# A decoder step with routed experts: the gather and the scatter of each group of three expert items are dealt out between weight pieces, and the last scatter is split in two

**Trace summary.** How to read it: one execution, slowest core, us unless ns; L and a number is a source line. 1 busy time by engine, 2 the same in 40 slices (tenths; PEclk the granted TensorE clock), 3 DMA queues, 4 the chain that set the end, 5 groups by cost and what they waited for, 6 DMA issues and landing times.

```text
span 1908.0 us, 30795 instructions
## 1 busy us (share of the span) xinstructions
PE 1808.2 (95%) x12287; PEld 1648.4 (86%) x12287; DVE 1290.4 (68%) x1836; ACT 1060.4 (56%) x1709; POOL 367.7 (19%) x334
## 2 busy tenths in 40 slices
PE   7999989999899998999999999799899999989997
PEld 6999979997799998999989987688788888878886
DVE  4764776542556567655855533698879978978986
ACT  4445445443545454445445534377667866766775
POOL 4970332000000007932231000040012003000000
PEclk9999989999899998999979999899999999999999
DMA  7554345547655453553446367379959978986994
GB/s 296 177 172 163 122 141 182 200 170 288 226 175 193 168 207 126 191 180 134 144 124 248 134 248 292 121 267 355 358 212 350 370 259 298 363 330 228 355 363 167
DMA packets 73603, 434.07 MB, mean 227 GB/s; under 512 B 8373, under 2 KB 13045, under 8 KB 33013
## 3 DMA queue, kind: packets, MB, share of 16 engines
q1 hardware_dynamic: 71332, 425.19, 61.8%
q0 software_dynamic: 2128, 6.92, 1.0%
HBM read 407.59 MB, written 24.48 MB: 226 GB/s over the span
## 4 chain that ended last, share of the span: by engine, by line
PE 81%; DVE 10%; DMA 5%; ACT 2%; issue 1%; SPq 0%; DVEq 0%; ACTq 0%
PE ps L1134 16%; PE ps L576 14%; PE ps L577 14%; PE ps L578 13%; PE ps L1160 8%; DVE wL L301 3%; DMA ring<-x_down_dram 2%; PE ps L1117 2%; PE ps L556 2%; DVE stream L1886 2%; PE ps L816 1%; DMA ring<-x_gu_dram 1%; PE ps L1172 1%; DVE proj L1943 1%; PE ps L797 1%; ACT wH L295 1%
## 5 line engine op out<-in xcount | busy, mean ns | idle before, releaser
L301 DVE TENSOR_TENSOR wL<-ring,wH 128x1024 fp32r<-128x1024 f32 (+1 forms) x704 | 834.4, 1216 | 383.6 <-ACT wH L295 379.2
L295 ACT ACTIVATE wH<-ring 128x1024 fp32r<-128x1024 f32 (+1 forms) x704 | 709.1, 1026 | 280.2 <-PE ps L578 117.6
L576 PE MATMUL ps<-hH,wH 128*128 128x264 f32 x1376 | 400.7, 291 | 14.3 <-DVE hL L1669 7.8
L577 PE MATMUL ps<-hL,wH 128*128 128x264 f32 x1376 | 392.5, 285 | 0.0
L578 PE MATMUL ps<-hH,wL 128*128 128x264 f32 x1376 | 392.0, 285 | 0.0
L1134 PE MATMUL ps<-wH,projR 128*128 128x512 f32 (+1 forms) x1152 | 294.0, 377 | 0.3 <-ACT wH L295 0.3
L576 PEld LDWEIGHTS ps<-hH,wH 128*128 128x128 f32 x1376 | 261.1, 190 | 23.0 <-issue 19.0
L577 PEld LDWEIGHTS ps<-hL,wH 128*128 128x128 f32 x1376 | 261.7, 190 | 0.6
L578 PEld LDWEIGHTS ps<-hH,wL 128*128 128x128 f32 x1376 | 260.5, 189 | 0.0
L576 PE MATMUL ps<-projR,wH 128*128 128x264 f32 (+1 forms) x816 | 239.0, 293 | 15.8 <-DVE projR L2041 7.1
L1134 PEld LDWEIGHTS ps<-wH,projR 128*128 128x128 f32 x1152 | 211.0, 188 | 35.9 <-issue 1.4
(11 more groups left out here) (365 smaller groups left out, 2394.6 us busy)
## 6 DMA issues: line engine op xcount, KB each, us to landing
ring<-x_gu_dram SPq DMA_DIRECT2D x96, 1024.0 KB, 7.1
ring<-x_down_dram SPq DMA_DIRECT2D x60, 1024.0 KB, 7.0
ring<-w_in_dram SPq DMA_DIRECT2D x56, 1024.0 KB, 4.9
ring<-x_gu_dram SPq DMA_DIRECT2D x48, 768.0 KB, 5.7
ring<-w_gu_dram SPq DMA_DIRECT2D x22, 1024.0 KB, 4.9
stream<-states_dram SPq DMA_DIRECT2D x32, 512.0 KB, 4.2
ring<-w_out_dram SPq DMA_DIRECT2D x16, 1024.0 KB, 4.9
o_states_dram<-stream SPq DMA_DIRECT2D x32, 512.0 KB, 4.4
```

Of the source, the lines that this page charges most:

```text
L295: act.activation(wH[:, buf * PIECE:buf * PIECE + n], slot(s, half * n, n), ACT.Copy).then_inc(hi_ready, 1)
L301: dve.tensor_tensor(wL[:, buf * PIECE:buf * PIECE + n], slot(s, half * n, n), f32(wH[:, buf * PIECE:buf * PIECE + n]), ALU.subtract).then_ ...
L576: pe.matmul(dst, wh, high(k0 + k), start=k0 + k == 0, stop=False)
L577: pe.matmul(dst, wh, low(k0 + k), start=False, stop=False)
```

**Starting point.**

| what | value |
|---|---|
| median of three runs | 1915.89 us |
| the profiled execution, its own time | 1909.86 us |
| its span in the profile | 1908.0 us |
| TensorE matmuls, busy | 1808.2 us, 95% |
| VectorE busy | 1290.4 us, 68% |
| ScalarE busy | 1060.4 us, 56% |
| GpSimd busy | 367.7 us, 19% |
| mean TensorE clock granted | 0.972 of full speed |
| mean DMA rate | 227 GB/s |

**Computes.**

```python
D_MODEL, N_EXPERTS, TOP_K, D_EXPERT = 1024, 8, 2, 1408

def moe_swiglu(h, w_router, w_gate, w_up, w_down):
    logits = jnp.einsum('bld,de->ble', h, w_router).astype(jnp.float32)
    top_val, top_idx = lax.top_k(logits, TOP_K)
    gate = jax.nn.softmax(top_val, axis=-1)
    combine = jnp.einsum('blk,blke->ble', gate, jax.nn.one_hot(top_idx, N_EXPERTS, dtype=jnp.float32)).astype(h.dtype)
    out = jnp.zeros_like(h)
    for e in range(N_EXPERTS):
        act = jax.nn.silu(h @ w_gate[e]) * (h @ w_up[e])
        out = out + combine[..., e:e + 1] * (act @ w_down[e])
    return out
...
x = x + ffn(rmsnorm(x, lp['norm_ffn']))
```

**Patch.** On TensorE `gather` and `scatter` now do one of their 8 column tiles per call. A gather's tile follows each of the first 8 down pieces of a group's third item; a scatter's tile follows each gate-and-up piece of chunk 1 of the next item. The transposes of chunks 0 and 1 (`turn_chunk`) move from the end of the following chunk to its fourth piece. Of the last group, the first two items are scattered during the last item's down pieces, and only the last item after it. The PSUM banks of both are chosen anew, two in turn. The queues of ScalarE and VectorE follow piece by piece.

```diff
+JOBS = [tuple(range(GROUP * g, GROUP * g + GROUP)) for g in range(GROUPS - 1)] + [(ITEMS - 3, ITEMS - 2), (ITEMS - 1,)]
...
         def gather_bank(g, k):
-            free = (CHUNKS * GROUP * g + (g == 0)) % 2
-            return (6, 7, free, 2 + free)[k % 4]
+            if g == 0:
+                return (6, 7, 1, 3)[k % 4]
+            return (7, CHUNKS * GROUP * g % 2)[k % 2]
+
+        def scatter_bank(job, k):
+            return ((4, 5) if len(JOBS[job]) == GROUP else (7, CHUNKS * ITEMS % 2))[k % 2]
...
 # TensorE
-                gather(0)
+                for k in range(KT):
+                    gather(0, k)
                 slot_sums(0)
                 for i in range(ITEMS):
+                    g = i // GROUP
                     for c_ in range(CHUNKS):
                         for k in range(KT):
                             gate_up(i, c_, k)
-                        if c_ == 0 and i and i % GROUP == 0:
-                            scatter(i // GROUP - 1)
-                        if c_:
-                            turn_chunk(CHUNKS * i + c_ - 1)
-                    if i % GROUP == GROUP - 1 and i < ITEMS - 1:
-                        gather(i // GROUP + 1)
-                        slot_sums(i // GROUP + 1)
+                            if c_ == 1 and i and i % GROUP == 0:
+                                scatter(g - 1, k)
+                            if c_ and k == 3:
+                                turn_chunk(CHUNKS * i + c_ - 1)
                     for f in range(F_TILES):
                         if f == 5:
                             turn_chunk(CHUNKS * i + 2)
                         down(i, f)
-                scatter(GROUPS - 1)
+                        if i == ITEMS - 1 and f < KT:
+                            scatter(len(JOBS) - 2, f)
+                        elif i % GROUP == GROUP - 1 and f < KT:
+                            gather(g + 1, f)
+                        elif i % GROUP == GROUP - 1 and i < ITEMS - 1 and f == KT:
+                            slot_sums(g + 1)
+                for k in range(KT):
+                    scatter(len(JOBS) - 1, k)
+                    if k >= 2:
+                        norm_part((l + 1) * NORMS, k - 2, hT)
...
 # VectorE (ScalarE's queue alike: gather_high, silu, turned_high)
                 for p in range(N_ITEM_PIECES):
                     i, j = divmod(p, ITEM_PIECES)
+                    f = j - GU_ITEM - 1
                     if p + AHEAD < N_ITEM_PIECES:
                         split_low(dve, r, *item_piece((p + AHEAD) % ITEM_PIECES))
+                    if i and i % GROUP == 0 and KT < j <= 2 * KT:
+                        add_job(i // GROUP - 1, j - KT - 1)
                     if j == 0 and i:
                         out_low(i - 1)
-                    elif j == KT:
-                        if i and i % GROUP == 0:
-                            add_group(i // GROUP - 1)
-                        multiply(i, 0)
-                    elif j == 2 * KT:
-                        multiply(i, 1)
-                        turned_low(i, 0)
-                    elif j == 3 * KT:
-                        multiply(i, 2)
-                        turned_low(i, 1)
-                        if i % GROUP == GROUP - 1 and i < ITEMS - 1:
-                            gather_low(i // GROUP + 1)
-                            slots_taken(i // GROUP + 1)
+                    elif j in (KT, 2 * KT, 3 * KT):
+                        multiply(i, j // KT - 1)
+                    elif j in (KT + 4, 2 * KT + 4):
+                        turned_low(i, j // KT - 1)
                     elif j == 3 * KT + 5:
                         turned_low(i, 2)
+                    if i == ITEMS - 1 and 0 <= f < KT:
+                        add_job(len(JOBS) - 2, f)
+                    elif i % GROUP == GROUP - 1 and 0 <= f < KT:
+                        gather_low(i // GROUP + 1, f)
+                    elif i % GROUP == GROUP - 1 and i < ITEMS - 1 and f == KT + 1:
+                        slots_taken(i // GROUP + 1)
```

More of the change, by code:

```diff
@@ L1107, in slot_sums, with gather @@
                     ins.then_inc(slots_mm, 1)
[L1109 to L1118, removed]
+                def gather(g, k):
+                    if k == 0:
+                        pe.wait_ge(place, g + 1)
+                        pe.wait_ge(rt_dve, TOK_LOW[2])
+                    b = gather_bank(g, k)
+                    take_bank(b, gx_lo, g * KT + k + 1)
+                    for n_, tt in enumerate((0, 0, 1, 1, 2)):
+                        ins = pe.matmul(bank(b, 0, SPAN), token_part(n_)[:, k * P:(k + 1) * P], place_part(tt), start=n_ == 0, stop=n_ == 4)
+                    ins.then_inc(gx, 1)
                 def gate_up(i, c_, k):
@@ L1161, in down, with scatter @@
                     ins.then_inc(piece_done, 1)
[L1163 to L1175, removed]
-                gather(0)
+                def scatter(job, k):
+                    items = JOBS[job]
+                    if k == 0:
+                        pe.wait_ge(out_lo, items[-1] + 1)
+                        pe.wait_ge(back, items[-1] // GROUP + 1)
+                    b = scatter_bank(job, k)
+                    take_bank(b, m_add, job * KT + k + 1)
+                    for i in items:
+                        m = i % GROUP
+                        for part in range(2):
+                            ins = pe.matmul(bank(b, 0, NT), outs(m, part)[:, k * P:(k + 1) * P], back_part(m), start=(i, part) == (items[0], 0), stop=(i, part) == (items[-1], 1))
+                    ins.then_inc(m_scat, 1)
+                for k in range(KT):
+                    gather(0, k)
                 slot_sums(0)
                 for i in range(ITEMS):
+                    g = i // GROUP
                     for c_ in range(CHUNKS):
@@ L1589, in _, with gather_high @@
                 QM = Q0 + piece_of["ffn"]
[L1591 to L1595, removed]
+                def gather_high(g, k):
+                    act.wait_ge(gx, g * KT + k + 1)
+                    act.activation(xg(0, k), bank(gather_bank(g, k), 0, SPAN), ACT.Copy).then_inc(gx_hi, 1)
                 def silu(i, c_):
@@ L1620, in out_high @@
                     ins.then_inc(out_hi, 1)
-                gather_high(0)
+                for k in range(KT):
+                    gather_high(0, k)
                 for p in range(N_ITEM_PIECES):
                     i, j = divmod(p, ITEM_PIECES)
+                    f = j - GU_ITEM - 1
                     if p + AHEAD < N_ITEM_PIECES:
@@ L1628, in _ @@
                         out_high(i - 1)
-                    elif j == KT:
-                        silu(i, 0)
-                    elif j == 2 * KT:
-                        silu(i, 1)
-                        turned_high(i, 0)
-                    elif j == 3 * KT:
-                        silu(i, 2)
-                        turned_high(i, 1)
-                        if i % GROUP == GROUP - 1 and i < ITEMS - 1:
-                            gather_high(i // GROUP + 1)
+                    elif j in (KT, 2 * KT, 3 * KT):
+                        silu(i, j // KT - 1)
+                    elif j in (KT + 4, 2 * KT + 4):
+                        turned_high(i, j // KT - 1)
                     elif j == 3 * KT + 5:
                         turned_high(i, 2)
+                    if i % GROUP == GROUP - 1 and i < ITEMS - 1 and 0 <= f < KT:
+                        gather_high(i // GROUP + 1, f)
                 act.preload_act_table_set("natural_log_exp_and_others")
@@ L1643, in _ @@
                 for j in range(KT):
-                    act.wait_ge(m_add, (GROUPS - 1) * KT + j + 1)
+                    act.wait_ge(m_add, (len(JOBS) - 1) * KT + j + 1)
                     square(j, xT, hT)
@@ L2157, in slots_taken, with gather_low @@
                     dve.sem_inc(slots_in, 1)
[L2159 to L2163, removed]
+                def gather_low(g, k):
+                    dve.wait_ge(gx_hi, g * KT + k + 1)
+                    dve.tensor_tensor(xg(1, k), bank(gather_bank(g, k), 0, SPAN), f32(xg(0, k)), ALU.subtract).then_inc(gx_lo, 1)
                 def multiply(i, c_):
@@ L2187, in out_low, with add_job @@
                     ins.then_inc(out_lo, 1)
[L2189 to L2195, removed]
+                def add_job(job, k):
+                    dve.wait_ge(m_scat, job * KT + k + 1)
+                    dve.tensor_tensor(tile(xT, k), bank(scatter_bank(job, k), 0, NT), tile(xT, k), ALU.add).then_inc(m_add, 1)
+                for k in range(KT):
+                    gather_low(0, k)
                 slots_taken(0)
@@ L2205, in _ @@
                     i, j = divmod(p, ITEM_PIECES)
+                    f = j - GU_ITEM - 1
                     if p + AHEAD < N_ITEM_PIECES:
                         split_low(dve, r, *item_piece((p + AHEAD) % ITEM_PIECES))
+                    if i and i % GROUP == 0 and KT < j <= 2 * KT:
+                        add_job(i // GROUP - 1, j - KT - 1)
                     if j == 0 and i:
```

(24 more changed lines are left out.)

**Forecast.** TensorE was taken to bound the experts' stage, so gains could come only from waits and clock: 12 + 5 + 5 = 22 us off 1915.9 us gives 1894 us, with 1884 to 1908 us to hold 8 times in 10.

**Effect.** The change takes 1890.17 us, the median of four runs (1886.83 to 1892.92), against 1917.39 us for the kernel before in the same comparison. The two medians differ by 27 us. The profiled execution took 1890.83 us, with a span of 1889.0 us.

What follows compares the result with a forecast made beforehand.

Steps and rivals of the forecast that it cites:

- The first term, the waits: Ahead of the three later gathers, TensorE's 15.6 us of waits for VectorE's turned low part fall to about 3: 12 us saved.
- The second term, the clock: In the three later gathers, full clock instead of 0.81 cuts 40 matmuls from 8.83 to about 7.1 us: 5 us saved.
- The third term, the scatters: Three scatters, each holding TensorE 7.6 us for 5.8 us of work by columns, save 1.8 us each: 5 us.
- The last scatter: Splitting it moves matmuls into an item where TensorE is just as full, so nothing was counted for it.
- DMA taking half of the gain back: Main rival, in the experts' stage: a late block now stops a down piece directly; half the gain lost gives 1905 us.
- The way to end slower: 48 dealt tiles each wait 0.8 us for ScalarE and VectorE: 38 us against 22, giving 1932 us; over 1% slower: 0.08.

**Why the prediction held, and where it was off.**

The forecast was 1894 us (1884 to 1908) from 1915.9 us; the kernel took 1890.2 us, 27 us less by the medians and 24 us less by the ratio of the runs (19 to 30), against the 22 us forecast. Direction and mechanism held.

**The main cause** is that a wait in a fixed place is gone. The weights arrive in blocks of two pieces, and each piece is split by ScalarE and VectorE into a high and a low part before TensorE uses it. Before the change TensorE did the whole gather of the next group (the matmuls that collect its tokens) right behind a group's last gate-and-up chunk. The gather's first matmul needed the PSUM bank (PSUM is the memory that matmuls write to) that held the turned, that is transposed, chunk 1, and VectorE read that bank only after it had split both pieces of a weight block that landed late. TensorE stood there for 15.6 us in three waits of 4.5 to 6.1 us, and the three gathers then ran at a granted clock of 0.77 to 0.81, 8.8 to 9.2 us each. After the change TensorE's waits ahead of a gather sum to 0.7 us. The wait is cured in two ways, and either is enough. With only the transposes moved four pieces into the next chunk, and nothing dealt out, the kernel is 15 us faster (ratio 0.992, interval 0.9893 to 0.9948). With everything dealt out and the transposes left late it is 28 us faster (0.9854, interval 0.9821 to 0.9888). In the profiled executions the stage and the tail together were 18.7 us shorter in the first, 24.4 us in the second and 22.1 us in the change. In the first the bank is free before the late block comes. In the second TensorE does a down piece that is already split, and then one gather tile at a time, into banks that do not hold the turned chunk 1; the new banks and the dealing were not tried apart, so their shares stay open.

**The first term, the waits,** was put at 12 us saved with 3 us left over. The trace shows 14.9 us saved (15.6 less 0.7). The forecast named the split of a late piece as what stood ahead in the queue; that was half of it. When the turned part was moved ahead of the second piece's split alone, the wait only fell from 15.6 to 9.3 us and the kernel gained 6 us (2 to 10), because the first piece of the same block stood one step earlier. What has to be passed is the whole block.

**The second term, the clock,** was put at 5 us. The gathers' tiles now take 0.87 to 0.89 us for 5 matmuls at clock 1.00, about 7.0 us a gather, and the 26.8 us of three gathers (8.83, 8.81 and 9.18) became about 21, so 5.8 us. The clock belongs to the wait: with the waits cut to about 3 us it was still 0.82 and the second group's gather took 8.70 us; with only the transposes early, where the gather halts for 0.5 us, it was 1.00. The Trainium skill, "TensorE: Matmul & The Clock Gate", section "HAM oscillation — how this bites in real kernels", describes a kernel whose waits on DMA for the next slice of an operand make each stretch behind them start at the low clock; this case's trace agrees, with 0.77 to 0.81 behind the waits and 1.00 without them.

**The third term, the scatters,** was put at 5 us: each held TensorE for 7.6 us, of which 5.8 us are work by its columns. The dealt tiles take 8 x 0.74 = 5.9 us, so 4.9 us for three. With only the scatters dealt out the kernel gained 7 us (2 to 11).

**The last scatter,** of which two thirds moved into the last item's down pieces, was counted as nothing. The 32 matmuls that moved cost about 3.9 us at the 0.123 us of a scatter matmul, since TensorE had no idle time in the last item to hide them in (before the change it was busy for 46.76 of the last 46.79 us of the stage), and the first of their tiles waited 0.9 us. The tail shortened from 21.7 to 19.6 us, by 2.1 us and not by 3.9 us. What was left in it ran at a granted clock of 0.50 over a stretch of 6.1 us (a wait of 0.5 us within it), where before only the first 3.9 us of the scatter were slowed, at a mean of 0.59; by these clocks I estimate that 1.4 of the missing 1.8 us are this (half of 6.1 us, less 41% of 3.9 us). By this count the split costs 2.7 us, and yet the kernel with the last scatter whole was no faster: it took 1891.3 us against 1890.2 us, with ratios to before of 0.9894 and 0.9873 (20 and 24 us gained, intervals 16 to 25 and 19 to 30). What this part is worth stays open.

Added up from the traces the three terms give 14.9 + 5.8 + 4.9 = 25.6 us. Against them stand 3.9 us less 2.1 us for the last scatter, and 1.3 us of new waits (0.9 us at the moved scatter tile, 0.6 us ahead of down pieces, and 0.5 instead of 0.7 us at weight pieces). That makes 22.5 us; the two profiled executions differ by 20.0 us in the stage and 2.1 us in the tail. So it is in part luck that the forecast's 22 us stands so close to the 22.1 us of the traces: its terms were 3.6 us too small in sum, and about as much that it had not counted went back.

**The rivals** did not come. DMA taking half of the gain back (1905 us) was possible, since its share had been 0.97 in a dense stretch. But the waits at weight pieces were 0.5 us in sum, against 0.7 us before, and the stage's rate rose only from 317 to 327 GB/s. The same 327 GB/s came with whole gathers and early transposes, so evening the load did not cause the 15 us that this kernel gained. The way to end slower, each dealt tile waiting 0.8 us for ScalarE and VectorE with two banks in turn, showed 1.6 us of waits in all for 24 gather tiles and 32 scatter tiles.

The Trainium skill, "Perfetto Trace Analysis", section "Optimization Strategy", advises to find the gaps on the engine that one optimizes, see what blocks it, and let that dependency start sooner. The early transposes are this advice applied: TensorE's waits for the turned low part went from 15.6 us to none ahead of a gather.

**What to carry to other kernels.**

Where the engine that sets the end waits again and again at the same line, look at what stands ahead of the releaser in its own queue: a small, long finished piece of work behind a conversion that waits for DMA is as late as the DMA. Move it ahead of the whole late block, or give the waiting engine work that is already prepared and that needs nothing from behind it; here one of the two was enough, and their gains did not add (15 us for the first, 28 us for the second with the scatters dealt out too, 24 us for both together). Moving matmuls into a stretch where TensorE is already full lengthens that stretch by them, even if it visibly shortens the tail; here the runs could not tell the two places apart.

**What the runs showed of the hardware.**

Shortening TensorE's waits did not shorten the low clock behind them. With the turned parts ahead of one split the three waits were about 3 us each instead of 4.5 to 6.1 us, yet the gathers behind them took 8.70, 8.74 and 9.94 us (27.4 us), against 8.83, 8.81 and 9.18 us (26.8 us) before. The clock came back only where the waits all but went: with the transposes early the same stretches ran at 1.00 (2.4 GHz), with halts of up to 1.0 us within them.

In the tail the low clock lasted longer after the change. Behind a wait of 2.9 us the whole last scatter had a mean of 0.59 over 3.9 us and then 1.00. Behind a wait of 2.8 us the third of it that was left, with the matmuls of the norm between its tiles, ran at 0.50 over 6.1 us, a wait of 0.5 us within them, and a pair of its matmuls took 0.44 us there against 0.24 us afterwards. It is one execution of each.

GpSimd was busier in the stage in every kernel with dealt-out scatters: 70.7 to 74.0 us, against 62.6 to 63.9 us where the scatters were whole, with the same 39 instructions. Its 12 compares of 128x264 for the scatter average 1612 to 1718 ns in the four kernels with dealt-out scatters and 1157 to 1160 ns in the four with whole ones (spans on this engine are rough). The three compares that follow the first dealt-out scatter of the change took 4.61 us together; behind the same scatter done whole they took 2.78 us. Why they are slower in their new place was not tested, and it cost nothing here: TensorE shows no wait for this engine.
